# Drained value tiles, a k-outer prefix, a split first memory block and x rows landed in the residual tiles

### What does this kernel compute?

```python
h = x @ w_in          # gates | A: u, v | B: q, k, v, g | C: q
va = standardize(gelu(v)) * g + b;  ya = (gelu(u) * spatial_gate(va)) @ w_proj_a
o, s_fin = retention(rotary(q), rotary(k), vr, state)      # 8 heads
yb = (silu(g) * groupnorm(o)) @ w_proj_b
mk, mv = mem @ w_mem_k, mem @ w_mem_v
yc = attend(qm, mk, mv) @ w_proj_c
merged = sigmoid(gates_a)*ya + sigmoid(gates_b)*yb + sigmoid(gates_c)*yc
x1 = LN(ALPHA*x + merged @ w_out)
y = LN(ALPHA*x1 + (silu(x1 @ w_gate) * (x1 @ w_up)) @ w_down)
```

### What was edited?

Prefix: the first half of the keys runs with the contraction in four outer groups over 8 PSUM banks; inputs are laid out by group and loaded in the order of use; the second half likewise by weight quarter; the products with x wait for a quarter of the columns each; the rotary tables hold 64 columns, and the scaled keys have 8 buffers. Drain: each of the pipeline's 5 last steps computes one value tile. The value rows' scale and bias run on DVE in two fused operations instead of three on DVE and POOL. Memory block 0 loads in two pieces, issued in the last head; the load of block 3 is issued ahead of POOL's last row work, and the block's matmuls stand ahead of the key transposes. In the attention stage, scores of tile 0 follow the first u tile. x rows land in the residual sum's own tiles (`R[i]`), two blocks excepted. In the last feed-forward group two blocks of one tile follow each other, and the reciprocal of the norm is taken a block later.

```diff
-        xP = bf(R0, 8192).rearrange("p (i k n) -> p i k n", i=NPRE, k=16)
+        xP = bf(R0, 8192).rearrange("p (g i k n) -> p g i k n", g=4, i=NPRE, k=4)
         WKP = [bf(R0 + 8192 + i * 4096, 4096).rearrange("p (k n) -> p k n", k=16) for i in range(2)]
-        xk = [bf(a, 1024) for a in [38128] + [45296 + i * 1024 for i in range(7)]]
-        CFP = f32(X0 + 2048, 2048).rearrange("p (w t d) -> p w t d", w=2, t=8)
+        xk = [bf(45296 + g * 2048, 2048).rearrange("p (i n) -> p i n", n=512) for g in range(3)]
+        xk3 = [bf(a, 1024).rearrange("p (i n) -> p i n", n=512) for a in (51440, 38128)]
+        def xk_of(fb, i):
+            block = xk[fb // 4][:, i, :] if fb < 12 else xk3[i // 4][:, i % 4, :]
+            return block[:, (fb % 4) * 128:(fb % 4 + 1) * 128]
+        CFP = f32(X0 + 2048, 1024).rearrange("p (w t d) -> p w t d", w=2, t=8)
         Kp = bf(X0 + 4096, 4096).rearrange("p (i n) -> p i n", i=NPRE)
         Gp = bf(B0_, 9216).rearrange("p (h z) -> p h z", h=8)
-        kf0 = [f32(T0 + i * 512, 512) for i in range(2)]
+        kf0 = [f32(B0_ + 4608 + i * 512, 512) for i in range(8)]
...
+        wkp_0 = [bf(a, 2048).rearrange("p (k n) -> p k n", k=8) for a in (45296, 21744)]
+        def wkp_of(j, k):
+            return wkp_0[k // 8][:, k % 8, :] if j == 0 else wkp[j][:, k, :]
...
-        o_blocks = ([(i, 0) for i in range(NT)] + [(0, 1), (1, 1), (2, 1), (0, 2), (1, 2), (0, 3)]
-                    + [b for i in range(1, 7) for b in ((i + 1, 2), (i + 2, 1), (i, 3))] + [(8, 2), (7, 3), (8, 3)])
+        o_blocks = ([(i, 0) for i in range(NT)] + [(0, 1), (1, 1), (2, 1), (3, 1), (0, 2), (1, 2), (0, 3)]
+                    + [b for i in range(1, 6) for b in ((i + 1, 2), (i + 3, 1), (i, 3))]
+                    + [(7, 2), (6, 3), (8, 2), (7, 3), (8, 3)])
...
-            return ([(n, i) for i in range(3) for n in (0, 1)] + [(n, i) for n in (2, 3) for i in range(3)]
+            return ([(n, i) for i in range(3) for n in (0, 1)] + [(n, i) for i in range(3) for n in (2, 3)]
                     + [(n, i) for i in range(3, NT) for n in range(4)])
...
+            first = [ring.take(t, "k0", (0, i), (kf0_ev, (0, i))) for i in range(NPRE)]
+            for kg in range(4):
+                t.wait_ge(*wkp0_in[kg][0])
                 for i in range(NPRE):
-                    t.wait_ge(*xp_in[i][0])
-                    p = ring.take(t, "k0", (hf, i), (kf0_ev, (hf, i)))
-                    for k in range(16):
-                        if i == 0 and hf == 0 and k % 4 == 0:
-                            t.wait_ge(*wkp0_in[k // 4][0])
-                        if i == 0 and hf == 1 and k == 0:
-                            t.wait_ge(*wkp1_in[3])
-                        x = t.matmul(p, xP[:, i, k, :], WKP[hf][:, k, :], start=k == 0, stop=k == 15)
-                    x.then_inc(*k0_mm(hf, i))
+                    if i == 0:
+                        t.wait_ge(*xp_in[kg + 1 if kg else 0][0])
+                    if i == 4 and kg == 0:
+                        t.wait_ge(*xp_in[1][0])
+                    for k in range(4):
+                        x = t.matmul(first[i], xP[:, kg, i, k, :], WKP[0][:, kg * 4 + k, :], start=kg == 0 and k == 0, stop=kg == 3 and k == 3)
+                    if kg == 3:
+                        x.then_inc(*k0_mm(0, i))
+            second = []
+            for kg in range(4):
+                t.wait_ge(*wkp1_in[kg][0])
+                for i in range(NPRE):
+                    if kg == 0:
+                        second.append(ring.take(t, "k0", (1, i), (kf0_ev, (1, i))))
+                    for k in range(kg * 4, kg * 4 + 4):
+                        x = t.matmul(second[i], xP[:, kg, i, k % 4, :], WKP[1][:, k, :], start=k == 0, stop=k == 15)
+                    if kg == 3:
+                        x.then_inc(*k0_mm(1, i))
...
+                    if hf == 0 and fb % 4 == 0:
+                        t.wait_ge(*xk_in[fb // 4][0 if fb < 12 else 1])
                     for i in range(NPRE):
-                        if hf == 0 and fb == 0 and i == 0:
-                            t.wait_ge(*xk_in[NPRE - 1])
-                        x = t.matmul(p, xk[i][:, fb * 128:(fb + 1) * 128], Kp[:, i, hf * 512:(hf + 1) * 512],
+                        x = t.matmul(p, xk_of(fb, i), Kp[:, i, hf * 512:(hf + 1) * 512],
...
+            ring_d = banks((0, 1, 2))
+            def va_row(n, i, ring_):
+                p = ring_.take(t, "va", (n, i), (va_act, ("g", n, i)))
+                for k in range(16):
+                    x = t.matmul(p, xT[:, i, k, :], WV[n][:, k, :], start=k == 0, stop=k == 15)
+                x.then_inc(*va_mm(n, i))
...
+                else:
+                    if step == len(b_items):
+                        t.wait_ge(*wv_in[0][0])
+                    va_row(0, step - len(b_items), ring_d)
...
+            for i in range(N_DRAIN, NT):
+                va_row(0, i, ring)
             t.wait_ge(*mem_in[0])
             mem_rows(0)
-            va_rows(1)
+            t.wait_ge(*wv_in[1][0])
+            for i in range(NT):
+                va_row(1, i, ring)
             mem_rows(1)
             mem_rows(2)
+            mem_rows(3)
             t.wait_ge(*c_dve["kv", 1, 1])
             for mt in range(2):
                 p = ring.take(t, "kT", (mt,), (c_act, ("kT", mt))).bitcast(BF16)
                 for c in range(8):
                     x = t.transpose(p[:, c * 128:(c + 1) * 128], kb[:, mt, c * 128:(c + 1) * 128], ident)
                 x.then_inc(*c_pe("kT", mt))
-            mem_rows(3)
...
+                if s:
+                    scores(s)
                 t.wait_ge(*wu_in[s % 2][s])
                 u_unit(s, 0)
+                if s == 0:
+                    scores(s)
+                    accv = [banks((6 + n,)).take(t, "cs", (n,), (c_dve if n else c_act, ("cs", n))) for n in range(2)]
...
+                y, s, (n, i) = vh[x % 4], x % 2, va_items[x]
+                v.wait_ge(*lna_in[0])
+                for q in range(2):
+                    c0 = n * 512 + q * 256
+                    z = v.scalar_tensor_tensor(y[:, q * 256:(q + 1) * 256], y[:, q * 256:(q + 1) * 256], amv[s][:, q, 0:1],
+                                               LNA[:, c0:c0 + 256], ALU.subtract, ALU.mult)
+                z.then_inc(*a_dve("n", x))
+                v.wait_ge(*a_dve["n", x])
                 v.wait_ge(*a_pool["rstd", x])
                 for q in range(2):
-                    yq = y[:, q * 256:(q + 1) * 256]
-                    z = v.tensor_scalar(yq, yq, amv[s][:, q, 0:1], ars[s][:, q:q + 1], ALU.subtract, ALU.mult)
-                z.then_inc(*a_dve("n", x))
-                v.wait_ge(*a_dve["n", x])
-                v.wait_ge(*lna_in[0])
-                v.tensor_tensor(y, y, LNA[:, n * 512:(n + 1) * 512], ALU.mult).then_inc(*a_dve("g", x))
+                    c0 = n * 512 + q * 256
+                    to = y[:, q * 256:(q + 1) * 256] if i == NOWN else vlb[i][:, c0:c0 + 256]
+                    z = v.scalar_tensor_tensor(to, y[:, q * 256:(q + 1) * 256], ars[s][:, q:q + 1],
+                                               LNA[:, 1024 + c0:1280 + c0], ALU.mult, ALU.add)
+                z.then_inc(*a_dve("vb", x))
...
             for x, (i, n) in enumerate(o_blocks):
-                v.wait_ge(*xres_in[x % 3][x])
+                y = R[i][:, n * 512:(n + 1) * 512]
+                if x < 2:
+                    v.wait_ge(*xres_in[x][x])
+                elif n == 0:
+                    v.wait_ge(*slot_in[i]["x", i])
+                elif n == 1:
+                    v.wait_ge(*slot_in[9 + i]["x", i])
                 v.wait_ge(*o_pe["o", i, n])
-                v.scalar_tensor_tensor(R[i][:, n * 512:(n + 1) * 512], xres[x % 3], ALPHA, bank("y", i, n),
+                v.scalar_tensor_tensor(y, xres[x] if x < 2 else y, ALPHA, bank("y", i, n),
...
+                    if g < NG - 1:
+                        continue
+                    if (n, i) in ((2, 1), (2, 2)) or (n == 0 and i >= 3):
+                        f_rstd(i - 1)
+                    if (n, i) in ((3, 1), (3, 2)) or (n == 1 and 3 <= i < NOWN):
+                        f_gain(i - 1)
+                    if n == 3:
                         f_norm(i)
-                        if i == 1:
-                            f_gain(0)
-                        if i == 2:
-                            f_gain(1)
-                    if g == NG - 1 and n == 1 and 3 <= i < NOWN:
-                        f_gain(i - 1)
+            f_rstd(NT - 1)
...
+            for q in range(4):
                 keys_pre(0, q)
-            for i in range(1, NPRE):
-                x_pre_tile(i)
+                if q == 0:
+                    g.dma_start(out=xP[:, 0, 0:4, :, :], in_=xT_pre[0, :, 0:4, :, :]).then_inc(*xp_in[0](0))
+                    g.dma_start(out=xP[:, 0, 4:8, :, :], in_=xT_pre[0, :, 4:8, :, :]).then_inc(*xp_in[1](0))
+                else:
```

(166 more changed lines are left out.)

45 lines of the change are left out of this document (17 added, 28 removed).

### What does the profiler show before the change?

How to read it: one execution, slowest core, us unless ns; L and a number is a source line. 1 busy time by engine, 2 the same in 40 slices (tenths; PEclk the granted TensorE clock), 3 DMA queues, 4 the chain that set the end, 5 groups by cost and what they waited for, 6 DMA issues and landing times.

```text
span 2763.5 us, 43134 instructions; the slowest of 8 cores (2744.9 to 2763.5 us)
## 1 busy us (share of the span) xinstructions
PE 2619.3 (95%) x15802; PEld 1382.5 (50%) x16048; DVE 899.5 (33%) x1912; ACT 528.7 (19%) x1160; POOL 312.8 (11%) x502
## 2 busy tenths in 40 slices
PE   5999999998698999999999989999999999999996
PEld 2466666663345555545555534554455445545542
DVE  2245656665305322222222248112111211121148
ACT  1334434341116311111111015000000000000011
POOL 2000000014211111101110000000000000010003
PEclk9999999999899999999999999999999999999998
DMA  9965555448696744334433563621641443064323
GB/s 164 185 121 133 134 129 127 123 102 163 116 178 103 122 77 73 50 70 77 77 56 60 97 166 84 127 50 35 111 76 31 82 93 63 16 113 78 61 47 132
DMA packets 72315, 269.56 MB, mean 98 GB/s; under 512 B 8112, under 2 KB 10288, under 8 KB 62256
## 3 DMA queue, kind: packets, MB, share of 16 engines
q0 software_dynamic: 55008, 201.06, 42.8%
q1 hardware_dynamic: 17104, 65.74, 6.9%
HBM read 437.91 MB, written 29.88 MB: 169 GB/s over the span
## 4 chain that ended last, share of the span: by engine, by line
PE 80%; DMA 10%; DVE 4%; issue 3%; ACT 1%; POOL 0%; DVEq 0%; another core or an unknown queue 0%; ACTq 0%; SPq 0%; POOLq 0%
PE ps L669 25%; PE ps L629 23%; PE ps L678 10%; PE ps L445 6%; DMA st_s<-arena 3%; PE ps L413 2%; PE ps L649 2%; PE ps L387 2%; PE ps L397 2%; DMA arena<-x_own 2%; DMA arena<-w_mem 2%; PE ps L583 2%; PE ps L484 1%; DMA arena<-xT_pre 1%; PE ps L518 1%
## 5 line engine op out<-in xcount | busy, mean ns | idle before, releaser
L669 PE MATMUL ps<-arena 128*128 128x512 bf16 (+1 forms) x4145 | 684.3, 325 | 4.2
L629 PE MATMUL ps<-arena 128*128 128x512 bf16 (+1 forms) x3792 | 623.3, 326 | 4.8 <-DMA arena<-w_mix 2.3
L669 PEld LDWEIGHTS ps<-arena 128*128 128x128 bf16 x4224 | 354.7, 98 | 333.3 <-issue 1.4
L629 PEld LDWEIGHTS ps<-arena 128*128 128x128 bf16 x3840 | 322.4, 98 | 305.7 <-issue 4.6
L678 PE MATMUL ps<-arena 128*128 128x512 bf16 x1552 | 340.7, 379 | 1.7
L1248 DVE TENSOR_TENSOR arena<-arena,ps 128x512 bf16<-128x512 f32 x132 | 73.2, 555 | 600.5 <-PE ps L669 597.8
L445 PE MATMUL ps<-arena 128*128 128x512 bf16 x1097 | 254.0, 379 | 2.9
L678 PEld LDWEIGHTS ps<-arena 128*128 128x128 bf16 x1584 | 154.8, 98 | 186.0
L929 ACT ACTIVATE arena<-ps 128x512 f32<-128x512 f32 x132 | 64.8, 491 | 863.6 <-PE ps L669 863.5
L893 ACT ACTIVATE arena<-ps 128x512 f32<-128x512 f32 (+1 forms) x144 | 70.6, 491 | 548.5 <-PE ps L629 547.4
L445 PEld LDWEIGHTS ps<-arena 128*128 128x128 bf16 x1152 | 111.9, 98 | 122.1 <-issue 1.7
(11 more groups left out here) (155 smaller groups left out, 2048.6 us busy)
## 6 DMA issues: line engine op xcount, KB each, us to landing
arena<-w_gu POOLq DMA_DIRECT2D x88, 512.0 KB, 7.0
arena<-w_mix POOLq DMA_DIRECT2D x160, 256.0 KB, 8.8
arena<-w_ret POOLq DMA_DIRECT2D x8, 3072.0 KB, 26.4
arena<-w_fd POOLq DMA_DIRECT2D x16, 1152.0 KB, 10.9
arena<-state SPq DMA_DIRECT2D x16, 1024.0 KB, 5.1
st_s<-arena SPq DMA_DIRECT2D x16, 1024.0 KB, 7.0
arena<-w_mem POOLq DMA_DIRECT2D x4, 2048.0 KB, 18.8
arena<-ckT POOLq DMA_DIRECT2D x16, 512.0 KB, 17.2
```

The source lines that it names most:

```text
L629: x = t.matmul(over(p, gi) if src is xT else p[:, 0:n], w[:, k % 8, :], toks(src, k, gi), start=k == 0, stop=k == nk - 1)
L669: x = t.matmul(p[:, 0:n], wgu[(2 * c + q) % 6][:, k, :], mT[:, k, o:o + n], start=k == 0, stop=k == 15)
```

### How long did it take before?

| | before |
|---|---|
| median of 3 runs (lowest to highest) | 2766.58 us (2766.2 to 2767.73) |
| profiled execution: its time, its span | 2765.03 us, 2763.5 us |
| span of the 8 cores | 2744.9 to 2763.5 us |
| PE busy | 2619.3 us, 95% |
| DVE, ACT, POOL busy | 899.5, 528.7, 312.8 us |
| chain that ended last | PE 80%, DMA 10%, DVE 4%, issue 3% |

### Did it help?

Change in run time: -1.1%.

The changed kernel takes 2736.56 us (median; 2734.37 to 2739.77) against 2766.39 us: 29.8 us less, a ratio of 0.9894 with a 95% interval of 0.9882 to 0.9907. The profiled execution took 2736.95 us, its span is 2735.1 us, and the cores' spans run from 2713.8 to 2735.1 us. In some executions the cores of one die ran at a lower granted clock and took longer; the times given are of executions without this, unless said otherwise.

A forecast was written before the change was run, and what follows sets the result against it. TensorE, busy 95% of the span, was taken to bound the kernel; gains of 12 + 9 + 16 + 7 + 4 + 1 = 49 us, less 3 us, gave 2721 us, within 2706 to 2740 us.

The forecast's parts named there:

- Prefix: In the prefix's keys, PE starts on a quarter of weights and inputs; keys end near 78 us, not 90: about 12 us.
- Drain: Between 620 and 640 us, value tiles fill the 8.1 us in which PE is idle at reduced clock: about 9 us.
- collisions: Behind the earlier stages, above all after the drain, loads now meet PE earlier: 3 us taken off the gains.
- Memory block 3: At block 3's weights, a load issued near 705 us instead of 723 lands near 725; transposes are covered: about 16 us.
- Output projection: In the output projection, loading x rows ahead cures most of PE's 10.5 us wait for residual sums: about 7 us.
- this rival: In the output projection, x rows loaded ahead share the DMA engines with the last output weights; no chance given.
- Scores and attention: In the attention stage, the reordered scores give about 4 us.
- Tail: At the kernel's end, the tail gives 1 us.
- The strongest way to the other side: Full DMA engines make later stages wait as much as gained, the projection some 10 us more: near 2773 us; slower 0.02.

### Why the direction held, and where the terms missed

The forecast was a sum of gains of 49 us less 3 for collisions, 2721 us; measured were 29.8 us, 2736.6 us, which is inside the range of 2706 to 2740 with 3 us to spare. The direction was right, and the mechanism in the prefix and the drain. The main cause of the measured gain is PE's idle time taken away in these two places: the prefix done alone on the old kernel gives 9.7 us (2756.9 us against 2766.6, one execution), and taking the value tiles out of the drain again costs 10.4 us (2747.0 us against 2736.6). The rest is 10 us by these times and 13 by the mean starts of the stages on PE: about 3 at the memory blocks, 3.5 in the query stage and the attention together, 1 in the mix, 3 in the projection and 3 in the tail. Of the 18 us by which the gains of 49 us exceed the 30.8 us of the cores' mean, 13 are at memory block 3, 4 in the prefix and 4 in the projection; drain, mix and tail gave 3 us more than forecast.

- Prefix, where PE starts on a quarter of the weights and inputs, "about 12 us": 9.0 on the core profiled, 7.9 in the mean of the cores, 9.7 timed. Right mechanism, too large. The forecast moved the first half's 6.3 MB in 38 us and let the keys end near 78 us. The last group of xT_pre lands at 46.4 us, since the DMA engines move only 84 GB/s in the first 10 us and carry tables besides, and PE's last matmul of the keys starts at 82.2 us (91.3 before). The loads behind it were ahead of need, as said: the products with x follow without a wait. In the prefix alone on the old kernel the lead is 8.4 us at the retention heads and 9.9 at the feed-forward, so nothing took it back.
- Drain, whose idle steps are filled with value tiles, "about 9 us": 10.4 us timed, 7.8 us in the mean of the cores. Right, for the reason given: PE is busy for 9.08 and 9.77 us of the two ten-us windows where it was busy for 3.76 and 8.12.
- Memory block 3, whose weights PE waits for behind the value tiles, "about 16 us": this step failed; the mean over the cores shows 3 us at the memory blocks. The forecast let the load leave when its buffer is free, near 705 us in the old kernel, land 20 us later, near 725, and meet PE, which arrives near 719. In the changed kernel buffer, store and PE are all some 16 us earlier (the buffer is free at 688.4 us, PE arrives at 702.3), so what counts is the load's lag behind its buffer. It was 18.6 us in the old kernel (723.5 against 704.9) and 15.4 us in the changed one (703.8 against 688.4), where the forecast let it vanish; those 3 us are what the cores' mean shows won. From its arrival PE stood 24.8 us before block 3 in the old kernel (7.3 for the transposes' input, 1.9 with the transposes, 15.6 for the weights) and 20.9 us in the changed one: the wait for the transposes did vanish, and a longer one for the weights filled it. The change put the load ahead of the last of 18 row items alone, and the items before it were still held. What held them, and was left out of the forecast, is the first store of cv_s, 256 KB of the sample tile's value rows, whose buffer ScalarE needs again: it waited 17.8 us for it (16.1 in the old kernel), and GpSimd's row work stood still for 15.9 us. With the load issued four row items earlier the kernel took 2730.1 us, 0.9870 of the time before, and with the store and its wait left out 0.9872, where the changed kernel took 0.9894; PE's wait fell to 11.5 and 11.4 us in the two. Not to the 6 us of the forecast: issued right behind the release of its buffer, the load takes 24.0 and 23.0 us to land, since earlier loads are still in flight. The step's second miss is there, and it is the smaller one.
- Why a small store held it so long: its 256 KB landed 19.2 us after issue. A 2 MB memory block issued 1 us ahead of it took 25.9 us, and another memory block and two query blocks were in flight as well. How much of this is sharing the DMA engines' time and how much the order of completion, no run here tells apart. The Trainium skill, "DMA: Bandwidth & Descriptors", section on queues, rings and completion order, says that a DMA's semaphore increment lands only after every earlier write from the same DMA engine, across its queues. The trace doesn't contradict it: the store landed at 686.2 us, behind the memory block issued 5 us ahead of it (679.3 us) and ahead of the one issued 1 us before it (691.9 us).
- Output projection, x rows loaded ahead into the residual tiles, "about 7 us": 3 us in the mean of the cores and 1 us in time. The wait for x rows (10.5 us) went as forecast, but 13.2 us for w_out took its place. The forecast named this rival and gave it 3.5 us of its 10.5; that share was the mis-sized term. With the x rows loaded through three small buffers again the kernel took 2737.3 us, no different; with the 7.1 MB of x columns 512 to 2047 not loaded at all it took 2721 us and PE waited 1.7 us for w_out. So the projection is bound by its bytes: x rows and weights share DMA engines that run at 0.96 to 1.05 of their time from 1540 to 1620 us, and landing x in its place saves a buffer, no byte.
- Scores and attention, "about 4 us": 3.5 us in the mean of the cores for both stages together. The 3.9 us that the first scores waited for ScalarE and the 3.6 us for w_mq are gone, but ckT costs 8.9 us in the mean of the cores where it cost 2.1, and on the core profiled a wait of 3.6 us for ScalarE stands in the attention where one of 3.1 us stood. From 706 to 806 us the DMA engines are full, and PE comes 20 us earlier. This is what the 3 us for collisions stood for, too small. No run isolates the reordered scores, so that the size agrees may be luck.
- Tail, "1 us": from the start of the last matmul to the end 23.9 us became 21.0, 2.9 us won. No run isolates it.
- The strongest way to the other side was that the full DMA engines take each gain back, near 2773 us (its own words, no gain kept and 10 us more in the projection, add up to 2777 us). It did happen at ckT and at w_out in part, and not in the prefix and the drain. At block 3 the gain was lost in another way, with the DMA engines at 0.15 of their time between 696 and 706 us.
- The slowest core sets the time, and the cores differ most at block 3: in the changed kernel four of them wait 19.3 to 21.4 us for it and four 12.4 to 13.0 (14.2 to 17.2 and 9.5 to 10.5 us for all memory blocks before). No run shows why.

### What carries over to other kernels?

When a change brings an engine to a stage earlier, every load of the stages behind must be asked again when it is issued and by what: compare when the load leaves with when its buffer is free, since that lag moves with the engine and is not shortened by it. An issue moved ahead of the last item of a row of work still waits for all the items before it, and here the lag fell from 18.6 to 15.4 us only. A load issued from an in-order stream inherits every wait of that stream, here down to a 256 KB output store three engines away; moving one issue up by four row items gave 6.4 us. Where a wait is one for bytes, loading them elsewhere or in another order only gives it another name.

### What did the runs show of the hardware?

A 256 KB store to memory took 19.2 us to land with several MB of loads in flight, where a 1 MB store on the same queue landed in 5.1 us with the DMA engines at 0.61 of their time, its own bytes included. A 2 MB load took 19.1 us to land when it was issued with the DMA engines at 0.15 of their time, and 23.0 and 24.0 us when issued behind loads still in flight. Loads with a cast from float32 to bf16 move 164 to 179 GB/s of written bytes in the prefix, at a full DMA share, while the stretches of the projection in which, by the order of issue, x rows are copied without a cast reach 302 and 332 GB/s at the same share: a MB of weights costs nearly twice as much DMA time as a MB of x. PE's granted clock was 0.50 (1.2 GHz) from 706 to 716 us, after it had gone idle at 702, and it was back at 1.00 (2.4 GHz) in the window from 736 us.
